# One modulation slice of the dense stage moved, and the end's scaled tiles shared between two engines

**Trace summary.** How to read it: one execution, slowest core, us unless ns; L and a number is a source line. 1 busy time by engine, 2 the same in 40 slices (tenths; PEclk the granted TensorE clock), 3 DMA queues, 4 the chain that set the end, 5 groups by cost and what they waited for, 6 DMA issues and landing times.

```text
span 2368.0 us, 36216 instructions
## 1 busy us (share of the span) xinstructions
PE 2267.7 (96%) x15501; PEld 1597.9 (67%) x15502; DVE 917.9 (39%) x2168; ACT 384.6 (16%) x899; POOL 27.9 (1%) x52
## 2 busy tenths in 40 slices
PE   7989999998999999998999999989999999999999
PEld 5768998877763444434444444357589998769999
DVE  3664887448320000000000000034657734547763
ACT  3222100021320000000000000025411002531101
POOL 1010000000000000000000000000000000000000
PEclk8998999999899999999999999999999999999999
DMA  9471578932169999999989999983225453423540
GB/s 358 151 273 36 176 235 321 384 108 107 37 250 379 370 409 411 409 413 407 396 292 363 408 411 408 410 300 105 92 73 177 178 182 118 146 72 108 178 158 39
DMA packets 240083, 582.98 MB, mean 246 GB/s; under 512 B 22170, under 2 KB 106658, under 8 KB 227636
## 3 DMA queue, kind: packets, MB, share of 16 engines
q1 hardware_dynamic: 239348, 580.52, 66.0%
q0 software_dynamic: 576, 0.13, 0.0%
HBM read 579.58 MB, written 1.05 MB: 245 GB/s over the span
## 4 chain that ended last, share of the span: by engine, by line
PE 84%; DMA 6%; DVE 5%; ACT 2%; SPq 2%; issue 1%; DVEq 0%; ACTq 0%
PE wrk L2490 12%; PE acc L876 8%; PE acc L2550 5%; PE acc L3297 5%; PE acc L3329 5%; PE wrk L2475 4%; PE wrk L3329 4%; PE wrk L3297 4%; PE acc L879 3%; PE acc L1662 3%; DMA ring<-in_moe_w_down_dram 3%; PE wrk L2497 3%; PE wrk L1662 3%; PE acc L953 2%; PE acc L2533 2%; PE acc L968 2%
## 5 line engine op out<-in xcount | busy, mean ns | idle before, releaser
L2490 PE MATMUL wrk<-ring,hT 128*64 128x512 f32 (+1 forms) x1792 | 348.3, 542 | 6.8 <-DMA ring<-in_moe_w_up_dram 3.4
L2734 DVE TENSOR_TENSOR scratch<-scratch,wrk 128x512 f32<-128x512 f32 (+4 forms) x32 | 24.6, 768 | 802.7 <-PE wrk L2490 595.3
L2490 PEld LDWEIGHTS wrk<-ring,hT 128*64 128x64 f32 x1792 | 126.2, 137 | 204.2 <-issue 187.0
L876 PE MATMUL acc<-hT,ring 128*128 128x256 f32 x1024 | 234.0, 384 | 4.2 <-DVE scratch L935 2.9
L876 PEld LDWEIGHTS acc<-hT,ring 128*128 128x128 f32 x1024 | 193.4, 192 | 33.7 <-DVE scratch L935 3.9
L2550 PE MATMUL acc<-ring,scratch 128*64 128x512 f32 x784 | 177.7, 597 | 14.9 <-DMA ring<-in_moe_w_down_dram 14.9
L3374 DVE TENSOR_TENSOR ring<-ring 128x512 f32<-128x512 f32 (+1 forms) x192 | 155.2, 864 | 1.2
L2550 PEld LDWEIGHTS acc<-ring,scratch 128*64 128x64 f32 x784 | 54.0, 136 | 116.9 <-issue 102.3
L3329 PE MATMUL acc<-scratch,ring 128*128 128x128 f32 x1024 | 117.6, 275 | 0.0
L3329 PEld LDWEIGHTS acc<-scratch,ring 128*128 128x128 f32 x1024 | 116.0, 192 | 0.0
L2669 ACT ACTIVATE scratch<-wrk 128x512 f32<-128x512 f32 (+4 forms) x32 | 21.2, 661 | 527.6 <-PE wrk L2522 527.6
(11 more groups left out here) (463 smaller groups left out, 2996.2 us busy)
## 6 DMA issues: line engine op xcount, KB each, us to landing
ring<-in_moe_w_gate_dram SPq DMA_DIRECT2D x56, 2048.0 KB, 20.3
ring<-in_moe_w_up_dram SPq DMA_DIRECT2D x56, 2048.0 KB, 20.7
ring<-in_moe_w_down_dram SPq DMA_DIRECT2D x56, 2048.0 KB, 18.9
ring<-in_w_ada_dram SPq DMA_DIRECT2D x24, 2048.0 KB, 17.5
ring<-in_w_up_dram SPq DMA_DIRECT2D x32, 1024.0 KB, 6.6
ring<-in_w_down_dram SPq DMA_DIRECT2D x32, 1024.0 KB, 6.4
ring<-in_w_out_dram SPq DMA_DIRECT2D x8, 2048.0 KB, 8.8
ring<-in_w_in_dram SPq DMA_DIRECT2D x8, 1536.0 KB, 16.0
```

What stands on the lines that cost most here:

```text
L876: mm = pe.matmul(acc[p0:p0 + m, bank, 0:S], cols(k), hT[:, k, :], start=(k == 0), stop=(k == KD - 1))
L2490: mm = pe.matmul(flat_wrk[h * HD:h * HD + HD, lo:lo + n2], hT[:, k, 0:HD], w[:, at_, h * n2:(h + 1) * n2], start=(k == 0), stop=(k == KD - ...
```

**Timings so far.**

| what | value |
|---|---|
| time, median of 3 (lowest, highest) | 2372.68 us (2364.9, 2374.69) |
| the profiled execution's own time, its span | 2370.24 us, 2368.0 us |
| TensorE products busy | 2267.7 us (96%) |
| VectorE, ScalarE busy | 917.9 us (39%), 384.6 us (16%) |
| loads by the hardware queue | 580.52 MB, 66.0% of the 16 engines' span |
| 2 MB load of falling weights, from issue to landing (median) | 19.3 us |

**Task.**

```python
mod = cond @ w_ada[l] + b_ada[l]            # 6 x 1024 modulation values per layer, w_ada[l] is 1024 x 6144
sh1, sc1, g1, sh2, sc2, g2 = split(mod, 6)
...
h = rms_norm(x, g_norm_ffn[0]) * (1 + sc2) + sh2
y = (silu(h @ w_gate) * (h @ w_up)) @ w_down   # dense stage of layer 0, hidden width 2816
x = x + g2 * y
...                                         # layer 1 with its experts, then the second stack
return x * rsqrt(mean(x * x) + 1e-6) * final_gain
```

**Change tried.** In the dense stage the slice with index 5 moves from behind the eleventh rising step (step 10) to behind the first falling group (step 12), and the slices with index 11 and 12 move by one step. A second table says when TensorE adds up each slice. The first falling group waits for the last combination bank by bank. At the end ScalarE makes two of the eight scaled tiles and VectorE six, and TensorE turns the first half of each tile right behind the sums of its squares.

```diff
@@ -139,7 +139,8 @@
 
 
 D_UNITS = (F_DENSE // 256 + 1) // 2
-DENSE_ADA_AT = (0, 2, 4, 6, 8, 10, 12, 12, 13, 13, 14, 14, 15, 16)
+DENSE_ADA_AT = (0, 2, 4, 6, 8, 12, 12, 12, 13, 13, 14, 15, 16, 16)
+DENSE_SUM_AT = (2, 4, 6, 8, 10, 14, None, None, None, None, 16, 16, 17, 17)
 
 
 def d_pairs(u):
@@ -1673,11 +1674,11 @@
             last = g == len(DOWN_GROUPS) - 1
             w = slot_of(("down", g))[:, 0:n * KD].rearrange("p (j d) -> p j d", d=D)
             pe.wait_ge(*landing(("down", g)))
-            if g == 0:
-                pe.wait_ge(d_combined, 7 * D_RISES)
             if g == 2:
                 pe.wait_ge(ffn_act, d_tiles(D_UNITS - 1))
             for m in range(KD):
+                if g == 0 and m % 2 == 0:
+                    pe.wait_ge(d_combined, 7 * (D_RISES - 1) + LAST_READ[(6, 7, 3, 4)[m // 2]])
                 for j in range(n // P):
                     mm = pe.matmul(accv[:, m, :], w[:, j, m * P:(m + 1) * P], DENSE_TILES[:, 4 * g + j, :],
                                    start=(g == 0 and j == 0 and m % 2 == 0), stop=(last and j == n // P - 1), skip_group_check=True)
@@ -1699,8 +1700,8 @@
 
         def dense_pe(pe):
             for n in range(D_RISES + len(DOWN_GROUPS)):
-                for i in d_adas(n - 2) + (d_adas(n - 1) if n == D_RISES + len(DOWN_GROUPS) - 1 else []):
-                    if i not in LATE_SUMS:
+                for i, step in enumerate(DENSE_SUM_AT):
+                    if step == n:
                         ada_pe(pe, *DENSE_ADA[i])
                 if n < D_RISES:
                     dense_rise_pe(pe, n)
@@ -3565,14 +3566,19 @@
 
         end_squares = late_squares
         end_root = stat[:, 0:2]
+        END_BY_ACT = 2
+
+        def end_h(k):
+            return (act_done, at("act", "end h", k)) if k < END_BY_ACT else (dve_done, at("dve", "end h", k))
 
         def end_act(act):
             x_ready = residual_of(("mlp", 1))
             for k in range(KD):
                 act.wait_ge(*x_ready(k))
-                act.activation(end_squares[:, k, :], xT[:, k, :], ACT.Square).then_inc(act_done, up("act"))
-                act.activation(hT[:, k, :], xT[:, k, :], ACT.Identity, scale=column("final_gain_2", k), bias=0.0)\
-                   .then_inc(act_done, up("act", "end h", k))
+                act.activation(end_squares[:, k, :], xT[:, k, :], ACT.Square).then_inc(act_done, up("act", "end squares", k))
+                if k < END_BY_ACT:
+                    act.activation(hT[:, k, :], xT[:, k, :], ACT.Identity, scale=column("final_gain_2", k), bias=0.0)\
+                       .then_inc(act_done, up("act", "end h", k))
             act.wait_ge(dve_done, at("dve", "end mean square"))
             act.activation(end_root, end_root, ACT.Sqrt).then_inc(act_done, up("act", "end root"))
             act.wait_ge(dve_done, at("dve", "end scale"))
@@ -3582,17 +3588,26 @@
                    .then_inc(act_done, up("act", "result", t))
 
         def end_pe(pe):
+            def turned(k, t):
+                return pe.transpose(flat_acc[:, t * D + k * P:t * D + (k + 1) * P], hT[:, k, t * P:(t + 1) * P], ident)
+
             for k in range(KD):
-                pe.wait_ge(act_done, at("act", "end h", k))
+                pe.wait_ge(act_done, at("act", "end squares", k))
                 for t in range(2):
                     mm = pe.matmul(wrk[:, 2 + t, 0:1], end_squares[:, k, t * P:(t + 1) * P], ones[:, 0:1], start=(k == 0), stop=(k == KD - 1))
-            mm.then_inc(pe_done, up("pe", "end sums"))
-            for t in range(2):
-                for k in range(KD):
-                    mm = pe.transpose(flat_acc[:, t * D + k * P:t * D + (k + 1) * P], hT[:, k, t * P:(t + 1) * P], ident)
-                mm.then_inc(pe_done, up("pe", "result", t))
+                if k == KD - 1:
+                    mm.then_inc(pe_done, up("pe", "end sums"))
+                pe.wait_ge(*end_h(k))
+                mm = turned(k, 0)
+            mm.then_inc(pe_done, up("pe", "result", 0))
+            for k in range(KD):
+                mm = turned(k, 1)
+            mm.then_inc(pe_done, up("pe", "result", 1))
 
         def end_dve(dve):
+            settle(dve, "dve", dve_done)
+            for k in range(END_BY_ACT, KD):
+                dve.tensor_scalar(hT[:, k, :], xT[:, k, :], column("final_gain_2", k), None, ALU.mult).then_inc(dve_done, up("dve", "end h", k))
             dve.wait_ge(pe_done, at("pe", "end sums"))
             dve.tensor_scalar(end_root, wrk[:, 2:4, 0:1].rearrange("p b c -> p (b c)"), 1.0 / D, EPS, ALU.mult, ALU.add)\
                .then_inc(dve_done, up("dve", "end mean square"))
```

**Predicted.** The prediction took TensorE, busy 96% of the span, to bound both places. From 2372.7 us it took 1.8 us off for the dense stage and 1.0 us for the end, giving 2369.9 us, between 2364.5 and 2374.5 us.

**Outcome.** Run time stayed within half a per cent, down by 0.37%.

| what | before | after |
|---|---|---|
| time, median of 10 runs each | 2371.06 us | 2362.19 us (2357.8 to 2367.1) |
| ratio to before, 95% interval | | 0.9963 (0.9947 to 0.9979) |
| the same kernel once more, 12 runs beside 29 of before | 2371.0 us | 2365.0 us, ratio 0.9981 (0.9965 to 0.9997) |
| the profiled execution's own time, its span | 2370.24 us, 2368.0 us | 2364.98 us, 2362.9 us |
| TensorE products busy | 2267.7 us | 2259.5 us |

The kernel is faster, by 0.37% in the first measurement and by 0.19% in the second.

The account below looks back on a forecast made before the run.

Parts of the forecast that it names:

- The end brings 1.0 us, 3 us if the turns kept the clock high: End: gaps between sums go, some 0.6 us, and sums at high clock replace slow ones, some 0.4 us; 3 us if clock held.
- the small number: The 1.0 us taken off for the end, instead of the 3 us if turns beside the sums kept the clock high.
- The dense stage: 3.6 us are won at the start of the falling and mostly given back at the second group's weights; 1.8 us last: Dense stage: falling starts near 380.5 us, 3.6 us earlier; TensorE then waits for second group's weights; 1.8 us taken off.
- the 2.5 that I worked out: Dense stage: first falling group ends at 394.6 us, second group's weights land near 397.1 us, so TensorE waits between.
- the slower case: Wait at 394.6 us drops the clock (1.7 us), all 48 end instructions at half clock: 2375 us; slower by over 0.5%: 0.02.
- The fourth group's load lands sooner, and its wait of 1.84 us goes: Dense stage, wait at 429.32 us: fourth group's load moves ahead of one slice, lands some 5 us earlier; 1.8 us off.

**Why the prediction missed.**

The main cause of the gain is TensorE's clock at the end. Before, 32 column sums of one column each ran first and 16 turns behind them; the granted clock fell from 1.00 to about half among the sums and stayed there through the turns. With a turn behind every four records of sums it stays at 1.00 to the last turn, and the stretch from the first residual addition of the end to the last scaled output takes 7.83 us instead of 11.84. The windows (stretch, length, busy TensorE products, weight loads, VectorE, ScalarE, GpSimd; granted clock, DMA share, GB/s), before:

```profile
2355.00:2357.00 2.00, 1.80 (x14) 1.57 (x13) 0.71 (x4) 2.00 (x7) 0.00 (x0) 1.00 0.00 0
2357.00:2360.60 3.60, 3.50 (x18) 3.48 (x18) 0.00 (x0) 2.18 (x7) 0.00 (x0) 0.53 0.00 0
2360.60:2364.20 3.60, 3.56 (x17) 3.17 (x16) 1.08 (x3) 0.89 (x2) 0.00 (x0) 0.52 0.01 2
```

Three traces with sums and turns in two blocks show the fall, and five with the turns between the sums show none, so it is no chance of one execution. One pair shows what the order alone is worth. With VectorE making six of the tiles, TensorE is busy throughout in either order and does the same 48 records: with all turns behind all sums the clock fell to 0.50 and they took 8.21 us, and with the turns between the sums it stayed at 1.00 and they took 5.28 us. The last scaled output came 2.68 us earlier (10.51 to 7.83 us).

- *The end brings 1.0 us, 3 us if the turns kept the clock high.* This is the step that failed: the term was mis-sized. I named the mechanism and its price (3 us), and then put the small number into the sum, because I read the half clock as something that the count of instructions would run into anyway. It is the order that decides: 3.2 us came off the end (14.89 to 11.70 us, stores included). VectorE's six tiles without the turns between the sums left the clock at half and brought 1.33 us (11.84 to 10.51); the turns between the sums, with ScalarE making all tiles, brought 3.35 us (11.84 to 8.49). Part of these 3.35 us may be turns that now fill TensorE's waits for ScalarE, and this part was not separated from the clock. The stores behind the last output take 3.84 to 3.90 us in the five traces with the turns between the sums and 3.05, 3.05 and 4.83 us in the three others; why was not tested.
- *The dense stage: 3.6 us are won at the start of the falling and mostly given back at the second group's weights; 1.8 us last.* The mechanism was right and the size near: the falling half became 1.45 us shorter (87.26 to 85.81 us). The new wait is 3.42 us and not the 2.5 that I worked out, and the fall of the clock behind it, which I kept for the slower case, comes each time: 15.77 us instead of 14.06 for the second group in all five traces that have this order of loads. With the second group's weights loaded ahead of two slices, and the third's ahead of two more, both were gone in the one trace taken, and the half took 80.43 us.
- *The fourth group's load lands sooner, and its wait of 1.84 us goes.* That is so in each of those traces. It is worth more than I counted in executions where the clock falls behind the wait: with the old dense stage and the new end, the falling half took 88.97 us in one trace.
- *2369.9 us, between 2364.5 and 2374.5 us.* The sum started from 2372.7 us, the median of three executions; ten gave 2371.06, so 1.6 of the 7.7 us between the forecast and the first measurement lie in that start. The first measurement was 2362.19 us, 8.9 us less than before (5.0 to 12.6); the two stretches touched account for 4.6, just outside that interval. The same kernel measured again gave 4.5 us (0.7 to 8.3), the dense part alone 0.5 us (-2.4 to 3.3) and the end alone 3.3 us (-0.5 to 7.4). The 4.6 us are what the traces show; the two intervals of the whole change share 5.0 to 8.3 us, so the effect may be somewhat larger. I take most of the rest for chance in code that the change leaves as it is, but that was not shown, and the cause of the rest stays open.

Where such chance can lie is seen in the traces. The kernel of before alone took between 2361.84 and 2379.04 us in 29 executions, with a mean granted clock of 0.979 in the fastest and 0.973 in the slowest. Up to the last rising product, where the change only moves one slice in the last 14 us, eight traces lie between 377.98 and 386.44 us, and between the dense stage and the end they lie between 1881.03 and 1885.71 us. The windows of the first 200 us (columns as above), before:

```profile
0.00:50.00 50.00, 36.14 (x159) 22.61 (x161) 12.23 (x38) 16.15 (x31) 9.44 (x22) 0.86 1.01 353
...
100.00:150.00 50.00, 44.59 (x252) 34.80 (x252) 42.68 (x137) 11.85 (x28) 2.35 (x4) 0.97 0.48 171
150.00:200.00 50.00, 45.13 (x437) 32.16 (x438) 25.88 (x86) 21.14 (x48) 6.91 (x11) 0.86 0.54 183
```

and after:

```profile
0.00:50.00 50.00, 33.79 (x167) 21.29 (x169) 17.20 (x49) 16.55 (x32) 9.44 (x22) 0.90 1.01 354
...
100.00:150.00 50.00, 43.66 (x239) 32.54 (x237) 41.57 (x133) 10.17 (x23) 2.35 (x4) 0.93 0.45 158
150.00:200.00 50.00, 44.92 (x428) 31.27 (x430) 24.31 (x85) 20.12 (x49) 6.91 (x11) 0.81 0.52 180
```

The clock of after is higher in the first stretch and lower in the two others. One wait shows the same: with the old dense stage, the clock fell behind a wait of 1.90 us for weights in one execution (15.77 us for the group) and not behind one of 1.84 us in another (14.08 us). The Trainium skill, page "TensorE: Matmul & The Clock Gate", section "What's actually happening", states that the gate watches activity on a count that runs free of the kernel, so that the same kernel changes clock at different places. The traces agree in that the clock changes at different places in the same code, with the numbers just given; that a count running free is the reason, no run here shows.

**What to carry to other kernels.**

Where light instructions of TensorE (sums of one column) stand in a block, read the granted clock of that block and of what follows it; other work that is already there, put between them, may hold the clock, and was worth more here than work taken off the other engines. Where loads run back to back, a step moved off the path only wins until the next load that is waited for: follow the order of loads to the group behind it, and move that load too. And a median that moves by twice what the touched stretches show is a reason to measure again before looking for a hidden cause.

**What the hardware showed that I had not expected.**

The clock fell to half while TensorE was busy without a gap: with the sums in one block and no waits, the busy time was 1.00 us in each window of 1 us, and the granted clock went from 1.00 over 0.69 to 0.50. Turns placed between the sums held it at 1.00 in each of the five traces that have them. The Trainium skill, page "TensorE: Matmul & The Clock Gate", section "Part 4: PE-mode transpose", states that turns in TensorE's transpose mode do not count as activity in the way products do. By that rule the turns between the sums, which the kernel issues as `pe.transpose`, would have held nothing; here they did (7.83 us against 10.51 with the same tiles and the turns behind), so for this order the measurement decides. Turns in a block behind the sums did not bring the clock back at once: 16 of them took 3.65 us at 0.50 in that run and 3.65 us at 0.52 in the kernel before; with the dense part changed alone they took 3.43 us, and the clock rose only among the last of them (0.50 up to 2361.00 us, 0.89 in the half us behind it).
